# A decoder step on eight cores: key pages of the cache gathered into other places, gate blocks in another order

### What is the reference?

```python
z = rms_norm(h, norm_w) @ w_in
dq, dk, dv, dg, gq, gk, gv, gg, ga = split(z)      # 'dg', 'gg': gates; 'gq','gk','gv': linear attention
o_d = diff_attn_prompt(dq, dk, dv, lam, rel_bias)   # differential attention, 4 heads
S, o_g = gla_prompt(gq, gk, gv, lg)                 # gated linear attention, chunks of 128
# sample: the past comes from the paged cache
kp = cache_k[page_table]; vp = cache_v[page_table]  # 32 pages each
s_past = einsum('bqhmd,bkhmd->bhmqk', q, kp) * DIFF_SCALE + bias
a = softmax(concat([s_past, s_new])); p = a[0] - lam * a[1]
o = p[past] @ vp + p[new] @ v
y = h + concat([rms_norm(o_d) * silu(dg), rms_norm(o_g) * silu(gg)]) @ w_out
```

### What does the change do?

The order of the blocks becomes gk, q, q, gv, gv, dg, dg, gg, gg, gq, k ...: the values of the linear attention come ahead of the gates. Key pages 0 to 7 go into the place of the raw tokens (`first_pages` over `xraw`), pages 8 to 11 into the place of the exponents (`ff`), pages 12 to 19 again into the first place as its pages are scored, and from page 20 on into the ring. The prefix sums move to the ring's and its neighbours' place. The values' transposes (`turn_values`) move from behind the own units to behind unit 8. The own units take 3, 3, 2, 2, 2, 1, 1, 1, 1, 2 pages where they took 2, 2, 2, 2, 2, 1, 1, 2, 2, 2. The stores of the states, and behind them the first output block's load, wait until 31 of the 32 value pages are added.

```diff
-BLOCKS = ["gk", "q", "q", "dg", "dg", "gq", "gg", "gg", "gv", "gv", "k", "k", ...
+BLOCKS = ["gk", "q", "q", "gv", "gv", "dg", "dg", "gg", "gg", "gq", "k", "k", ...
+KT_PLACES, FF_PLACES = 8, (0, 1, 2, 4)
+IN_RING = 2 * KT_PLACES + len(FF_PLACES)
...
+    first_pages = Area(nc, REST, a1.at).take("first_pages", [P, KT_PLACES, W])
...
-    a3 = Area(nc, REST, V_AT)
+    a3 = Area(nc, E_AT, E_AT + 4 * PR * W)
     uth = a3.take("uth", [P, KT, CB], F32R)
-    utl = a3.take("utl", [P, KT, CB], F32R)
+    utl = [a3.take(f"utl{k}", [P, CB], F32R) for k in range(KT - 2)]
...
+    VALUES_TURN = own_unit("gv", 3) + 1
...
-    PAGE_COUNTS = (2, 2, 2, 2, 2, 1, 1, 2, 2, 2), (4, 4, 3, 3)
+    PAGE_COUNTS = (3, 3, 2, 2, 2, 1, 1, 1, 1, 2), (4, 4, 3, 3)
...
+    def page_at(n):
+        if n >= IN_RING:
+            return page[:, n % PR, :]
+        if in_ff(n):
+            return ff[:, FF_PLACES[n - KT_PLACES]].rearrange("p x m t -> p (x m t)")
+        return first_pages[:, (kt_turn(n) + 4) % KT_PLACES, :]
+
+    def in_ff(n):
+        return KT_PLACES <= n < KT_PLACES + len(FF_PLACES)
+
+    def kt_turn(n):
+        return n if n < KT_PLACES else n - len(FF_PLACES)
...
+    CLEAR_AT = IN_RING
-        return (3, 4, 3, 4, 3, 5, 6, 7)[g]
+        return (3, 4, 2, 3, 4, 5, 6, 7)[g]
...
+        sp.wait_ge(pv_done, NPAGES - 1)
         sp.wait_ge(st_out, 2)
...
+        def first_gathers(v):
+            x = 2 * (v - NT + 3)
+            pool.wait_ge(xn_done, v - 1)
+            pool.wait_ge(xn_hi, v - 1)
+            if v < NT:
+                pool.wait_ge(rstd_done, v + 1)
+            gather(kpool, x, x)
+            gather(kpool, x + 1, x + 1)
...
             pool.tensor_copy(xnh[0:r, n % 3, :], xraw[0:r, visit(j) % NX, :]).then_inc(xn_hi, 1)
+            if n == NU - 2:
+                pool.wait_ge(idx_done, 1)
+                first_gathers(NT - 3)
+        first_gathers(NT - 2)
+        first_gathers(NT - 1)
+        first_gathers(NT)
-        pool.wait_ge(idx_done, 1)
         pool.wait_ge(u_done, NU)
-        for p in range(NPAGES):
-            if p >= PR:
+        for p in range(KT_PLACES, NPAGES):
+            if p == IN_RING:
+                pool.wait_ge(s_done, 2)
+            if p >= IN_RING + PR:
                 pool.wait_ge(score_done, p - PR + 1)
+            elif KT_PLACES + len(FF_PLACES) <= p < IN_RING:
+                pool.wait_ge(score_done, p - KT_PLACES - len(FF_PLACES) + 1)
+            if p == CLEAR_AT:
+                pool.wait_ge(score_done, KT_PLACES + len(FF_PLACES))
+                pool.memset(ff[:, 0:LV - 1], 0.0).then_inc(ff_clear, 1)
             gather(kpool, p, p)
-            if p == PR + 1:
-                pool.memset(ff[:, 0:LV - 1], 0.0).then_inc(ff_clear, 1)
...
         def turn_values():
-            pe.wait_ge(z_out, NOWN)
+            pe.wait_ge(s_out, 2)
...
+            if n == VALUES_TURN:
+                turn_values()
-        turn_values()
```

More of the change, by code:

```diff
@@ L65 @@
 W0N = CB + 16
-BLOCKS = ["gk", "q", "q", "dg", "dg", "gq", "gg", "gg", "gv", "gv", "k", "k", "v", "v", "o", "o", "o", "o"]
+BLOCKS = ["gk", "q", "q", "gv", "gv", "dg", "dg", "gg", "gg", "gq", "k", "k", "v", "v", "o", "o", "o", "o"]
 NW = len(BLOCKS)
@@ L260, in hymba_core @@
     F_AT = a2.at
-    a3 = Area(nc, REST, V_AT)
+    a3 = Area(nc, E_AT, E_AT + 4 * PR * W)
     uth = a3.take("uth", [P, KT, CB], F32R)
-    utl = a3.take("utl", [P, KT, CB], F32R)
+    utl = [a3.take(f"utl{k}", [P, CB], F32R) for k in range(KT - 2)]
+    a3 = Area(nc, F_AT, SB_HIGH)
+    utl += [a3.take(f"utl{k}", [P, CB], F32R) for k in range(KT - 2, KT)]
     a4 = Area(nc, V_AT, E_AT)
@@ L352, in hymba_core @@
     page_in = [sem(f"page_in{n}") for n in range(PR)]
+    pair_in = [sem(f"pair_in{n}") for n in range(KT_PLACES // 2)]
     idx_done = sem("idx_done")
@@ L532, in hymba_core, with page_signal, wait_page @@
     TURN_S_AFTER = {0: GOWN - 1, **{n + 1: g for n, g in LAST_AFTER.items()}}
+    def page_at(n):
[8 more added lines that the diff above has]
+        return n if n < KT_PLACES else n - len(FF_PLACES)
+    def page_signal(n):
+        if n >= IN_RING or in_ff(n):
+            return page_in[n % PR]
+        return pair_in[kt_turn(n) % KT_PLACES // 2]
+    def wait_page(pe, n):
+        if n >= IN_RING:
+            before = sum(1 for m in range(KT_PLACES, KT_PLACES + len(FF_PLACES)) if m % PR == n % PR)
+            pe.wait_ge(page_in[n % PR], 16 * ((n - IN_RING) // PR + 1 + before))
+        elif in_ff(n):
+            pe.wait_ge(page_in[n % PR], 16)
+        else:
+            pe.wait_ge(page_signal(n), 32 * (kt_turn(n) // KT_PLACES + 1))
+    CLEAR_AT = IN_RING
     def group_bank(g):
-        return (3, 4, 3, 4, 3, 5, 6, 7)[g]
+        return (3, 4, 2, 3, 4, 5, 6, 7)[g]
     def group_scores(g, rows_=slice(0, P)):
@@ L703, in _, with gather @@
         pool.tensor_tensor(wa2_lo[:], wa2b[:], wa2_hi[:].bitcast(F32), ALU.subtract).then_inc(gate_in, 1)
+        def gather(pool_d, p, n):
+            pool.indirect_dma_start(page_at(n), None, pool_d,
+                                    bass.IndirectOffsetOnAxis(ap=idx[:, p:p + 1], axis=0))\
+                .then_inc(page_signal(n), 16)
+        def first_gathers(v):
[6 more added lines that the diff above has]
+            gather(kpool, x + 1, x + 1)
         for n in range(NU):
@@ L711, in _ @@
             pool.tensor_copy(xnh[0:r, n % 3, :], xraw[0:r, visit(j) % NX, :]).then_inc(xn_hi, 1)
-        def gather(pool_d, p, n):
-            pool.indirect_dma_start(page[:, n % PR, :], None, pool_d,
-                                    bass.IndirectOffsetOnAxis(ap=idx[:, p:p + 1], axis=0)).then_inc(page_in[n % PR], 16)
-        pool.wait_ge(idx_done, 1)
+            if n == NU - 2:
[4 more added lines that the diff above has]
+        first_gathers(NT)
         pool.wait_ge(u_done, NU)
-        for p in range(NPAGES):
-            if p >= PR:
+        for p in range(KT_PLACES, NPAGES):
+            if p == IN_RING:
+                pool.wait_ge(s_done, 2)
+            if p >= IN_RING + PR:
                 pool.wait_ge(score_done, p - PR + 1)
+            elif KT_PLACES + len(FF_PLACES) <= p < IN_RING:
[3 more added lines that the diff above has]
+                pool.memset(ff[:, 0:LV - 1], 0.0).then_inc(ff_clear, 1)
             gather(kpool, p, p)
-            if p == PR + 1:
-                pool.memset(ff[:, 0:LV - 1], 0.0).then_inc(ff_clear, 1)
         for p in range(NPAGES):
@@ L942, in state_before @@
                 c = slice(m * P, (m + 1) * P)
-                ins = three(bank[:, m, 0:CB], uth[:, k, c], utl[:, k, c], weights(0, w)[:, k, :],
+                ins = three(bank[:, m, 0:CB], uth[:, k, c], utl[k][:, c], weights(0, w)[:, k, :],
                             weights(1, w)[:, k, :], k == 0, k == KT - 1)
@@ L947, in turn_values @@
         def turn_values():
-            pe.wait_ge(z_out, NOWN)
+            pe.wait_ge(s_out, 2)
             for h in range(H):
-                pe.transpose(bank[:, 2, h * DV:(h + 1) * DV], gvt[:, h, 0:P], ident)
-                ins = pe.transpose(bank[0:TS, 5, h * DV:(h + 1) * DV], gvt[:, h, P:OWNC], ident)
+                pe.transpose(bank[:, 0, h * DV:(h + 1) * DV], gvt[:, h, 0:P], ident)
+                ins = pe.transpose(bank[0:TS, 1, h * DV:(h + 1) * DV], gvt[:, h, P:OWNC], ident)
             ins.then_inc(gvt_done, 1)
@@ L956, in score_page @@
             g = p // GP
-            pe.wait_ge(page_in[p % PR], 16 * (p // PR + 1))
+            wait_page(pe, p)
             if p == 0:
@@ L965, in score_page @@
                 elif g >= GOWN:
-                    pe.wait_ge(gvn_out, 2)
+                    pe.wait_ge(z_out, NOWN)
             at = (GP - 1 - x) * 2 * TS
@@ L969, in score_page @@
                 ins = pe.matmul(group_scores(g, slice(h * QUAD, (h + 1) * QUAD)), qd[:, h, at:at + QUAD],
-                                page[:, p % PR, h * PAGE:(h + 1) * PAGE], start=(x == 0), stop=(x == GP - 1))
+                                page_at(p)[:, h * PAGE:(h + 1) * PAGE], start=(x == 0), stop=(x == GP - 1))
             ins.then_inc(score_done, 1)
@@ L1004, in turn_keys @@
                 pe.wait_ge(kt_out, n)
-            else:
-                pe.wait_ge(gvn_out, 2)
             for x in range(2):
@@ L1025, in key_unit @@
             else:
-                pe.wait_ge(s_out, n + 1)
+                pe.wait_ge(gvn_out, 2)
             for k in range(KT):
@@ L1101, in add_values @@
                 pe.wait_ge(es_exp, 1)
-            pe.wait_ge(page_in[n % PR], 16 * (n // PR + 1))
+            wait_page(pe, n)
             for h in range(H):
                 ins = pe.matmul(bank[h * QUAD:h * QUAD + 2 * TS, 7, 0:DV], es[:, p, h].rearrange("p m t -> p (m t)"),
-                                page[:, n % PR, h * DV:(h + 1) * DV], start=(p == 0), stop=False)
+                                page_at(n)[:, h * DV:(h + 1) * DV], start=(p == 0), stop=False)
             ins.then_inc(pv_done, 1)
@@ L1446, in _ @@
```

(12 more changed lines are left out.)

### What does the profiler show before the change?

One profiled execution on the slowest core, in us unless ns is written; L12 is line 12 of the kernel. 1 busy time (PEld: TensorE's weight loads), 2 busy tenths in 40 slices (PEclk: granted clock), 3 DMA queues, 4 the chain that ended last, 5 costly groups with the idle time before them and its releaser, 6 DMA issues.

```text
span 325.4 us, 6667 instructions; the slowest of 8 cores (313.9 to 325.4 us)
## 1 busy us (share of the span) xinstructions
PE 304.4 (94%) x2679; PEld 270.9 (83%) x2679; DVE 191.2 (59%) x425; ACT 156.3 (48%) x334; POOL 85.4 (26%) x79
## 2 busy tenths in 40 slices
PE   8898999999998999988979999999998999999996
PEld 8686888987888889876969888888776888999995
DVE  3578999886688675654347743243636527353464
ACT  2779667733576555353333344325541543545330
POOL 0320121120370885656600455652000000000000
PEclk9999999999999899999979999999999999999999
DMA  7998986020589899965630363576000003431201
GB/s 188 277 299 239 218 221 231 28 98 8 149 263 291 274 286 327 297 191 178 201 129 0 99 173 116 159 215 234 0 2 5 0 2 113 126 121 64 68 0 66
DMA packets 17778, 48.43 MB, mean 149 GB/s; under 512 B 3176, under 2 KB 6640, under 8 KB 17748
## 3 DMA queue, kind: packets, MB, share of 16 engines
q1 hardware_dynamic: 12628, 31.23, 32.3%
q0 software_dynamic: 5120, 16.78, 16.6%
HBM read 46.59 MB, written 2.20 MB: 150 GB/s over the span
## 4 chain that ended last, share of the span: by engine, by line
PE 57%; DVE 23%; ACT 10%; issue 5%; DMA 2%; another core or an unknown queue 1%; SPq 0%; DVEq 0%; ACTq 0%
PE bank L738 9%; PE bank L740 8%; PE bank L739 8%; PE bank L744 6%; PE bank L745 5%; PE bank L969 3%; PE bank L1210 3%; DVE wl L1588 3%; PE bank L1170 2%; DMA raw<-w 2%; PE bank L1104 2%; ACT e L1511 1%; PE bank L1184 1%; DVE xnl L1684 1%
## 5 line engine op out<-in xcount | busy, mean ns | idle before, releaser
L738 PE MATMUL bank<-wh,xt_s 128*128 128x256 f32 x256 | 76.2, 298 | 0.0
L740 PE MATMUL bank<-wl,xt_s 128*128 128x256 f32 x256 | 72.6, 284 | 0.0
L739 PE MATMUL bank<-wh,xt_s 128*128 128x256 f32 x256 | 72.6, 283 | 0.0
L738 PEld LDWEIGHTS bank<-wh,xt_s 128*128 128x128 f32 x256 | 48.9, 191 | 4.2 <-issue 3.6
L1588 DVE TENSOR_TENSOR wl<-raw,wh 128x1024 fp32r<-128x1024 f32 (+1 forms) x30 | 36.7, 1227 | 21.8 <-ACT wh L1282 17.0
L714 POOL DMA_INDIRECT page<-kpool,idx x32 | 39.2, 1224 | 38.3 <-PE bank L969 17.4
L739 PEld LDWEIGHTS bank<-wh,xt_s 128*128 128x128 f32 x256 | 49.0, 192 | 0.0
L740 PEld LDWEIGHTS bank<-wl,xt_s 128*128 128x128 f32 x256 | 48.9, 191 | 0.0
L714 POOL DMA_INDIRECT page<-vpool,idx x32 | 31.5, 984 | 40.3 <-PE bank L1104 31.7
L744 PE MATMUL bank<-xt_s,wh 128*128 128x264 f32 x144 | 38.8, 304 | 1.2 <-DVE wl L1588 0.9
L745 PE MATMUL bank<-xt_s,wl 128*128 128x264 f32 x144 | 36.9, 290 | 0.0
(11 more groups left out here) (345 smaller groups left out, 658.5 us busy)
## 6 DMA issues: line engine op xcount, KB each, us to landing
raw<-w SPq DMA_DIRECT2D x34, 512.0 KB
xraw<-x SPq DMA_DIRECT2D x8, 512.0 KB, 9.8
xr<-xf SPq DMA_DIRECT2D x6, 512.0 KB, 10.7
raw<-w SPq DMA_DIRECT2D x2, 544.0 KB
skew_d<-band_d SPq DMA_DIRECT2D x4, 192.0 KB
xres<-xt SPq DMA_DIRECT2D x1, 528.0 KB, 3.8
yt<-ys SPq DMA_DIRECT2D x4, 132.0 KB
bias<-skew_d SPq DMA_DIRECT2D x2, 256.0 KB, 5.7
```

The costliest lines, as they stand in the source:

```text
L738: pe.matmul(out, ah, bh, start=start, stop=False)
L739: pe.matmul(out, al, bh, start=False, stop=False)
L740: return pe.matmul(out, ah, bl, start=False, stop=stop)
```

### How fast was the old version?

| | |
|---|---|
| time of the kernel, median of 3 | 328.23 us |
| time of the profiled execution | 327.52 us |
| its span on core 3 (all cores 313.9 to 325.4) | 325.4 us |
| TensorE busy | 304.4 us, 94% |
| VectorE / ScalarE / GpSimd busy | 191.2 / 156.3 / 85.4 us |
| mean granted TensorE clock, core 3 | 0.986 |
| gathers of pages, queue q0 | 5120 packets, 16.78 MB, 16.6% of the DMA engines' span |
| other DMA, queue q1 | 12628 packets, 31.23 MB, 32.3% |

### Faster or slower?

The edit cost 1.6% of the run time.

The changed kernel takes 333.3 us (median of 4 runs, 332.47 to 334.62) beside 328.2 us: 1.0159 times the kernel before, 95% interval 1.0112 to 1.0205. It is slower by about 5 us, where 3.7 us of gain were forecast.

The account below looks back on a forecast made before the run. The prediction took TensorE to bound the kernel almost everywhere, with unchanged arithmetic. Saved waits of 2.3 us before score products and about 1.4 us before key transposes gave 328.2 - 3.7 = 324.5 us, range 321.0 to 328.3 us.

Parts of the forecast that it names:

- 3.7 us of gain: Stretch of the pages: all of 2.3 us before score products and about 1.4 of 1.7 us before transposed keys go.
- the sum is the TensorE time that now passes waiting in the stretch of the pages: Whole kernel: TensorE's arithmetic is unchanged, so only its waits in the pages' stretch count, 3.7 us of them going.
- the values' transposes keep their cost and only move: Linear attention's values: their transposes on TensorE cost the same at the new place; nothing entered in the sum.
- the 2.3 us expected from the score products' waits: Directly before score products, TensorE's 2.3 us of waiting was to go entirely, as later pages and weight blocks land earlier.
- The 1.4 us expected from the wait before transposed keys: Before a transpose of keys, about 1.4 of TensorE's 1.7 us of waiting was to go.
- The way to a slower kernel that was named: First stage: two gathers before GpSimd's last token copy, early pages holding up a weight half; about 334 us without the gain.
- its two prices of 2.4 and 4 us: Slower way: last sum of the first stage delayed by 2.4 us, a weight half held up some 4 us.
- The late load of the output block: Output block's load falls where TensorE waits for no DMA; given nothing in the sum.

Follow-up runs that it names:

- the order alone: Kernel before with only the new block order and the early values' transposes; key pages, ring and output block as before: 334.5 us beside 327.5 us, ratio 1.0205.

### Why was the prediction wrong?

**What set the outcome.** The cause is the order of the weight blocks: it took some 7 us of TensorE's work away from where that work covered the last work of ScalarE and VectorE. In the kernel before, the values' blocks came last, and behind them TensorE had two sets of state products (3.0 us each) and eight transposes (about 1 us). Meanwhile ScalarE and VectorE finished the gates, the exponents, the decays and the splits of the first key block. The change moved that TensorE work some 20 us ahead and put the gates, whose sigmoids ScalarE and VectorE make, next to the end. TensorE then comes to the key units before their weights are split, and to the first transposes before the keys are normed: waits of up to 2.8 and 3.6 us that were not there. Moving the exponents and decays shortens the second; most of the first stays, from the splits that wait their turn among the gates' steps. The first transposed keys come about 6 us later (medians: 143.8 to 149.9 us on the longer die, 143.2 to 148.9 us on the other); the kernel is 5.1 us slower. With the new order, the early values' transposes and the new score banks alone, the pages gathered as before, the kernel took 333.2 us beside 328.3, a loss of 1.4 per cent; the whole change lost 1.6. With the exponents and decays moved behind the first key units and all else as changed, it took 329.1 us beside 327.5, a loss of 0.5 per cent. With two sets of products that nothing reads put in the old place, some 6 us of TensorE work, the loss grew by only some 2 us.

**The step that failed: "the sum is the TensorE time that now passes waiting in the stretch of the pages".** The order of the blocks entered the sum as nothing, and "the values' transposes keep their cost and only move" was taken as harmless. In its place the runs showed a loss of 1.4 per cent, some 4.7 us, from the new order and its score banks alone, with new waits of TensorE for VectorE and ScalarE. TensorE's own work is indeed unchanged (busy 304.4 us before and 305.0 us after). What counts at a stage's end is what the other engines still have to do while it runs. The profile before had it: on ScalarE's timeline the decays ran until 136.3 us and TensorE's last work before the key units until 137.8 us. A margin of 1.5 us, with 7 us of work about to leave from behind it, was there to be seen.

**The gain: 3.7 us for page waits and later transposes.** The gathers moved as they should: on the slowest core the first one is issued at 65.4 us and not at 86.2 us, GpSimd's wait for the raw tokens' last product fell from 14.6 to 1.7 us, the DMA share at 75 to 85 us rose from 0.18 to 0.41, and the score products wait 0.6 us on one core and next to nothing on the others. But the 2.3 us expected from the score products' waits were of the slowest core; the waits were 0.9 to 2.3 us on cores 0 to 3, 1.0 us on core 4 and none on cores 5 to 7, which the whole set of cores would have told. And those waits also vanish with the new order and score banks alone, the gathers as they were; that the later scores give late pages the time they need is likely, but not shown by itself. So the early gathers had nothing left to save: with and without them the new order lost 1.6 and 1.4 per cent, in intervals that overlap.

**The 1.4 us expected from the wait before transposed keys** went the other way. On the slowest core before, such a wait of 1.7 us ended at 164.7 us, behind the scores of the last page; it is still there after, 0.7 us on the slowest core (until 170.5 us) and 1.6 us on core 6. And on the slowest core after, one of 3.6 us has come up before the first transpose of all.

**The way to a slower kernel that was named** (two gathers ahead of GpSimd's last token copy, and a late weight half) did not happen: the last products with raw tokens start at 83.1 to 85.4 us, before at 83.0 to 85.0, and on the slowest core GpSimd had issued the two gathers and still waited 2.95 us for TensorE before that copy. The 334 us named for it (its two prices of 2.4 and 4 us make 334.6, and no row stood behind the 4) were near the truth by chance; the cause was another.

**The late load of the output block** was given nothing. From the first scores of the prompt to the end of the program the slowest core takes 94.7 us before and 94.6 after. No run moved it alone.

The Trainium skill's page "Perfetto Trace Analysis" says in its section "Identifying the Most-Contended Engine" to find the engine with the highest occupancy and to optimize that one first, TensorE being judged by its weight loads and its rate of arithmetic and not by its busy matmuls. By weight loads too that is TensorE here (82% against 58% and 47% for VectorE and ScalarE after), and the prediction also started from TensorE; but the chain at the handover is made of VectorE and ScalarE rows, so this case does not bear the rule out there. The same page's section "Optimization Strategies" fits better: when the matmul engine idles for others, work on the engines that block it. Here the move of some 4 us of ScalarE and VectorE work gave back 1.1 per cent, some 3.6 us.

**What stays open.** The key stage, from the first transposed keys to the last, takes 82 to 85 us on cores 0 to 3 and 77 to 81 on cores 4 to 7 before, 78 to 79 and 82 to 85 after. The two dies have changed places, but the key stage of the longer one is as long as before, and it starts about 6 us later. That the dies change places is no effect of the new order: runs of the kernel before show either die as the longer, each on its own chip. Why one die takes longer is not shown. The kernel with the exponents and decays moved is still 0.5% (1.6 us) over the one before, and what that is made of is not shown either. How much of the loss comes from the work that left the stage's end, and how much from the gates that came nearer to it, was not told apart. Six cores still wait 2.3 us before the first key unit, but the two that mostly set its time, cores 1 and 3, wait 0.8 us and not at all there; on core 3 smaller waits from 122 us on have put the first key unit at 142.0 us, beside 139.2 on core 0.

### What carries over to other kernels?

Before work of the busiest engine is moved, look at what the other engines do while it runs, above all at the end of a stage: the work may cost nothing where it stands, because it covers the tail of others. Compare, on each engine's timeline, when its last work before the handover ends and when the busiest engine gets there; the difference is all that can be taken away. And read a wait on every core before its length goes into a sum, since another chip can have its slowest core on the other die.

### What did the runs show of the hardware?

Which die takes longer goes with the chip. On one chip cores 0 to 3 were the longer in the kernel before (median 323.9 us, against 318.8 on cores 4 to 7) and in all four variants run there, as with the order alone (330.4 against 324.3); on another chip it was cores 4 to 7, in the kernel before (324.2 against 317.4) and in both variants, as with the order and the banks (330.0 against 324.3).

TensorE's granted clock was 1.00 on every core from 85 to 135 us after the change, where before it was 0.81 from 105 to 115 us on cores 2 and 3. After the new waits it fell: on core 7 to 0.66 from 150 to 160 us, following 3.8 us without a matmul in the ten before:

```profile
140.00:150.00 10.00, 6.20 (x73) 5.51 (x73) 4.67 (x8) 7.13 (x17) 1.89 (x2) 1.00 0.40 138
150.00:160.00 10.00, 9.48 (x95) 8.27 (x96) 4.65 (x11) 3.11 (x13) 4.96 (x5) 0.66 0.45 122
```

0.66 over ten microseconds is two thirds of them at the lower level of 1.2 GHz, 3.4 us less of full-speed work than at 2.4 GHz. The Trainium skill's page "TensorE: Matmul & The Clock Gate", section "What's actually happening", names the two levels and an idle engine as what brings the lower one; the trace agrees, with the fall right behind the wait. So a wait of 3.6 us cost more than itself here, but the mean clock of the slowest core was 0.986 before and 0.990 after: what is lost here was lost elsewhere before. And not every fall follows such a wait: ahead of the 0.81 before, TensorE on core 2 was busy 9.72 us of the ten from 95 to 105 us.
